# Dilated attention without sorted copies: TensorE reads queries and keys with a step

## The chip, the core and the metric

The kernel runs on one core of a Trainium2 chip. The metric is the device time of one execution in microseconds (us). The engines are TensorE (PE, with its weight loads shown apart as PEld), VectorE (DVE), ScalarE (ACT), GpSimd (POOL) and SyncE (SP), which issues most of the transfers. Each engine runs its own list of instructions in order, and semaphores order the lists against each other.

## What is computed

The reference is one layer of a decoder: an input projection, dilated sliding-window attention with 8 heads of 64 (mixer A), a gated linear recurrence (mixer B), and a merged output projection with a LayerNorm. The change touches the attention of the prompt, 2048 tokens. Cut to what matters:

```python
DILATED_CONFIGS = ((128, 1), (512, 4), (2048, 16))

def _dilated_prompt_cfg(q, k, v, rel_bias, window, dil):
    # positions of equal residue mod dil form a subsequence; on it the pattern
    # is a causal band of window // dil + 1 keys (129 for each of the three)
    L, W, BQ = T // dil, window // dil, ATTN_BLOCK          # BQ = 128
    a = a.reshape(B, L, dil, H, D).transpose(0, 2, 1, 3, 4) # for q, k and v
    kb = concatenate([previous block, own block])           # 256 keys a block of 128 queries
    ...
    s = einsum('...qhd,...khd->...hqk', q, k) * SCALE + bias
    p = exp(s - m); den = sum(p); out = p / den @ v
```

The three results of a head are merged later, weighted by their denominators.

## The kernel before

The kernel is a row of stages, each a block of its own: projections, the recurrence, `attention_prompt`, and `merge_and_project`. A stage begins on every engine when the one before has ended.

`attention_prompt` works through four groups `g` of two heads `x`. The transposed projection `projT` holds the queries and keys of a head as 64 rows of 2048 columns (one column a token). GpSimd loads these rows twice, into both halves of the 128 partitions of a tile of `raw`: `w = 0` is the queries, `w = 1` the keys (`load`, L1194). `split` then makes the operands of a product in reduced precision (`F32R`) whose rounding is made up for: `q2` holds the rounded queries in partitions 0 to 63 and their rest in 64 to 127 (cast L1204, subtraction L1208), `khi` the rounded keys in both halves, `klo` the rests of the keys (L1210). A score block is then two matmuls into the same PSUM tile: `q2` as weights, `khi` and then `klo` moving (L1326).

For a head there are three dilations `c`, `DILS = (1, 4, 16)`. Each has 16 blocks of 128 queries. A unit is two blocks (`y`), so a group has 48 units, `NU`, ordered by dilation, then head, then block. A block has 256 keys (`m = 2`, two matmuls of 256 moving columns) or, at the start of a residue's subsequence, 128 (`m = 1`): 1 block of 16 at dilation 1, 4 of 16 at dilation 4, all at dilation 16.

The blocks of dilation 4 and 16 want every fourth or sixteenth column. Before the change, GpSimd writes sorted copies for this (`sort`, L1219): the columns of `q2`, `khi`, `klo` are copied so that those of one residue lie side by side. There is one set of plain tiles and one of sorted tiles for both heads, and the sorted set holds first dilation 4 and then 16. GpSimd's order is: four splits of group g, the first loads of g + 1, the sorts of dilation 4, those of dilation 16 (each waits until TensorE has read the sorted tile of dilation 4 to its end), then the splits of g + 1, which wait in `split` for the plain tiles to be read.

TensorE's list for unit n is: the scores of n (L1326), the transposes of the probabilities of unit n - 2 (L1336), and the value products of unit n - 4 (L1350, two records for each matmul in full precision). VectorE turns scores into `a_prob` (L1262) and copies the transposes to `a_probT` (L1273). ScalarE takes the exponentials (L1287) and writes the outputs to `a_stage` (L1294). Scores have three PSUM tiles, so TensorE can be up to three units ahead. TensorE, VectorE and ScalarE run a loop of two passes with two groups each (`u` is the group in the pass). At the top of a pass TensorE does 14 products on the identity (`warm_up`, L1304). GpSimd's list was written out for all four groups. SyncE loads values and bias of a group two groups ahead and stores the results.

Of the kernel before, what the change touches and what calls it, by code (L numbers as in the profile page):

```python
# [11 lines left out]
F32 = mybir.dt.float32  # L12
F32R = mybir.dt.float32r
I32 = mybir.dt.int32
ALU = mybir.AluOpType
# [3 lines left out]
P = 128  # L19
D = 1024  # L20
KD = D // P
T = 2048
# [3 lines left out]
HA, DA = 8, 64  # L26
WA = HA * DA
NG = HA // 2
# [3 lines left out]
DILS = (1, 4, 16)  # L32
NC = len(DILS)
# [1040 lines left out]
def attention_prompt(nc, projT, projN, rep_p, ident_d, partials):  # L1074
# [12 lines left out]
                units.append((c, x, b))  # L1087
    NU = len(units)
    NGRP = NU // 4
    PER = NU // (2 * NC)  # L1090
    WARM = 14

    def block_keys(c, b):

        d = DILS[c]
        nj = NBK // d
        r, j = b // nj, b % nj
        q0 = P * b
        return (q0, q0 - P, 2) if j else (q0, q0, 1)

    def tiles(c, b0):

        out = []
        for y in range(2):
            n = block_keys(c, b0 + y)[2]
            out += [(y, b0 + y - n + 1 + m, 2 - n + m) for m in range(n)]
        return out

    def unit(n):

        return (n // NU, *units[n % NU])

    with ExitStack() as ctx:
        sb, ps, sem = region(ctx, nc)
        ident = sb("a_ident", [P, P])
        raw = sb("a_raw", [P, 2, T])
        plain = [sb(f"a_{n}", [P, 2, T], F32R) for n in ("q2", "khi", "klo")]
        sorted_ = [sb(f"a_{n}_sorted", [P, 2, T], F32R) for n in ("q2", "khi", "klo")]
        v = sb("a_v", [P, 2, NC, NBK, P])
        bias = sb("a_bias", [P, 2, 2, NC, 2 * P])  # L1120
        prob = sb("a_prob", [P, 4, 2, 2 * P])
# [5 lines left out]
        const, s_done, p_done, p_turn, e_done = (sem(f"a_{n}") for n in ("const", "s_done", "p_done", "p_turn", "e_done"))  # L1127
        t_done, pt_done, pv_done, o_out = (sem(f"a_{n}") for n in ("t_done", "pt_done", "pv_done", "o_out"))
        raw_landed = [sem(f"a_raw_landed{w}") for w in range(2)]
        hi_done, lo_done, sort_done = sem("a_hi_done"), sem("a_lo_done"), sem("a_sort_done")  # L1130
        bias_landed = [sem(f"a_bias_landed{u}") for u in range(2)]
        NLD = 6

        with nc.Block() as block:
# [54 lines left out]
            @block.gpsimd  # L1189
            def _(pool):  # L1190

                def load(g, x, w):
                    for half in range(2):
                        pool.dma_start(raw[half * DA:(half + 1) * DA, w], projT[w * NG + g, x * DA:(x + 1) * DA, 0:T]  # L1194
                                       ).then_inc(raw_landed[w], 16)

                def split(g, x, w):
                    item = 4 * g + 2 * x + w
                    pool.wait_ge(raw_landed[w], 32 * (2 * g + x + 1))
                    if g >= 1:  # L1200
                        pool.wait_ge(s_done, 2 * NU + NU * (g - 1) + PER * (x + 1))
                        pool.wait_ge(sort_done, 3 * (4 * (g - 1) + 2 + x + 1))
                    hi = plain[w][:, x]
                    nc.gpsimd.tensor_copy(hi, raw[:, w]).then_inc(hi_done, 1)  # L1204
                    pool.wait_ge(hi_done, item + 1)
                    if w == 0:
                        r = slice(DA, P)
                        nc.gpsimd.tensor_tensor(hi[r], raw[r, w], hi[r].bitcast(F32), ALU.subtract).then_inc(lo_done, 1)  # L1208
                    else:
                        nc.gpsimd.tensor_tensor(plain[2][:, x], raw[:, w], hi.bitcast(F32), ALU.subtract).then_inc(lo_done, 1)  # L1210
                    pool.wait_ge(lo_done, item + 1)

                def sort(g, c, x):
                    d = DILS[c]
                    before = NU * g + 2 * PER * c - PER * (1 - x) if c == 2 else NU * g - PER * (1 - x)
                    if before > 0:
                        pool.wait_ge(s_done, 2 * NU + before)
                    for src, dst in zip(plain, sorted_):
                        nc.gpsimd.tensor_copy(dst[:, x].rearrange("p (r m) -> p r m", r=d),  # L1219
                                                    src[:, x].bitcast(F32).rearrange("p (m r) -> p r m", r=d)  # L1220
                                              ).then_inc(sort_done, 1)

                for w in range(2):
                    load(0, 0, w)
                for g in range(NG):
                    for x in range(2):
                        for w in range(2):
                            split(g, x, w)
                            if x == 0:
                                load(g, 1, w)  # L1230
                    if g + 1 < NG:
                        for w in range(2):
                            load(g + 1, 0, w)
                    for c in (1, 2):
                        for x in range(2):
                            sort(g, c, x)

            def stage_slot(u, c):
                return (NC * u + c) % 2
# [58 lines left out]
            @block.tensor  # L1298
            def _(pe):
                def warm_up():  # L1300


                    for _ in range(WARM):
                        pe.matmul(t_ps[:, 0, 0:P], ident[:], ident[:], start=True, stop=True)  # L1304

                pe.wait_ge(const, 16)
                pe.sem_inc(t_done, 4)
                pe.sem_inc(pv_done, 3)
                pe.sem_inc(s_done, 2 * NU)
                with pe.Fori(0, NG // 2) as i:  # L1310
                    pe.wait_ge(pt_done, 2 * NU * i + 3)
                    pe.wait_ge(hi_done, 8 * i + 1)
                    warm_up()
                    for n in range(2 * NU + 4):
                        if n < 2 * NU:
                            u, c, x, b = unit(n)
                            if c == 0 and b == 0:
                                pe.wait_ge(lo_done, 8 * i + 4 * u + 2 * x + 2)
                            if c > 0 and b == 0:
                                pe.wait_ge(sort_done, 3 * (8 * i + 4 * u + 2 * (c - 1) + x + 1))  # L1320
                            q2, khi, klo = plain if c == 0 else sorted_
                            pe.wait_ge(p_done, 2 * NU * i + n + 1)
                            for y in range(2):
                                q0, k0, m = block_keys(c, b + y)
                                for a, k2 in enumerate((khi, klo)):
                                    mm = pe.matmul(s_ps[:, n % 3, y * 2 * P + (2 - m) * P:(y + 1) * 2 * P],  # L1326
                                                   q2[:, x, q0:q0 + P], k2[:, x, k0:k0 + m * P],
                                                   start=(a == 0), stop=(a == 1))
                            mm.then_inc(s_done, 1)
                        if 2 <= n < 2 * NU + 2:  # L1330
                            m = n - 2
                            _, c, x, b = unit(m)
                            pe.wait_ge(e_done, 2 * NU * i + m + 1)
                            pe.wait_ge(pt_done, 2 * NU * i + m + 1)
                            for a, (y, _, place) in enumerate(tiles(c, b)):
                                mm = pe.transpose(t_ps[:, m % 3, a * P:(a + 1) * P],  # L1336
                                                  prob[:, m % 4, y, place * P:(place + 1) * P], ident[:])
                            mm.then_inc(t_done, 1)
                        if n >= 4:
                            m = n - 4  # L1340
                            u, c, x, b = unit(m)
                            if m % NU == 0:
                                pe.wait_ge(landed[u], 16 * NLD * (i + 1))
                            pe.wait_ge(pt_done, 2 * NU * i + m + 4)
                            if m % 4 == 0:
                                pe.wait_ge(o_out, 2 * NGRP * i + m // 4 + 1)
                            ts = tiles(c, b)
                            for a, (y, vt, _) in enumerate(ts):
                                col = (2 * (m % 4) + y) * DA
                                mm = pe.matmul(o_ps[:, (m // 4) % 2, col:col + DA], probT[:, m % 3, a],  # L1350
                                               v[:, u, c, vt, x * DA:(x + 1) * DA],
                                               start=(a == 0 or ts[a - 1][0] != y),
                                               stop=(a == len(ts) - 1 or ts[a + 1][0] != y))
                            mm.then_inc(pv_done, 1)
# [375 lines left out]
```

## Time and profile before

| | |
|---|---|
| median of 3 runs | 1802.3 us (1800.33 to 1802.38) |
| profiled execution, own time | 1800.33 us |
| its span in the profile | 1798.5 us |
| TensorE busy | 1558.8 us, 87% of the span |
| VectorE busy | 785.5 us, 44% |
| ScalarE busy | 471.9 us, 26% |
| GpSimd busy | 375.1 us, 21% |
| mean granted clock of TensorE | 0.924 of full speed |
| attention stage, first split to last value product | 1168 to about 1515 us |

The span leaves out 1.8 us that lie around it in the execution's own time. Busy time counts what an engine executes, not what it waits for. TensorE's matmuls overlap in the profile, as the next one starts before the one before has drained: so the time that one costs is read from start to start, not from its duration. The granted clock is a share of 2.4 GHz; it stands at 1.00 or at 0.50 (1.2 GHz), and values between are mixtures within a window.

### The profile page before, as it was taken

The page shows a single profiled execution, that of the slowest core. Times are in us where ns is not written, and L with a number is a line of the kernel's source. Part 1 is how long each engine was busy: PE and PEld are TensorE (multiplying, and loading weights), DVE is VectorE, ACT ScalarE, POOL GpSimd, SP SyncE. Part 2 cuts the span into 40 slices and gives each one's busy share as a digit, 9 for nine tenths or more (in the row PEclk, how much of TensorE's full clock was granted, in tenths as well). Part 3 has the DMA queues.
Part 4 walks back from the last instruction along what each step waited for, and adds up shares of the span by engine and source line. Part 5 has one row for each costly group of instructions (what it writes and reads, how often), then busy time and mean ns, then how long its engine had stood idle before and what let it go on. Part 6 is the DMA issues. An engine that isn't in the chain of part 4 may idle for free. (4 is left out here: it accounts for less than half of the span.)

```text
span 1798.5 us, 26028 instructions
## 1 busy us (share of the span) xinstructions
PE 1558.8 (87%) x9834; PEld 1395.7 (78%) x9834; DVE 785.5 (44%) x2016; ACT 471.9 (26%) x1335; POOL 375.1 (21%) x229
## 2 busy tenths in 40 slices
PE   5799999996994999799989999469898896198997
PEld 4799999993783877577769999469898896177775
DVE  4100000004320213212117988237675674599995
ACT  3011111113000113222220122127675665322120
POOL 0000000000401001000000000088999893111111
PEclk9899999997996999899996999779999998599999
DMA  7978888877928468773720221392748323655641
GB/s 233 316 225 254 257 257 257 257 234 217 284 85 253 140 231 286 238 264 124 243 94 1 72 77 64 84 234 64 171 117 189 76 71 88 260 186 182 220 159 41
DMA packets 175149, 319.68 MB, mean 178 GB/s; under 512 B 14675, under 2 KB 114451, under 8 KB 168723
## 3 DMA queue, kind: packets, MB, share of 16 engines
q1 hardware_dynamic: 158892, 220.04, 38.0%
q10 hardware_dynamic: 9216, 66.85, 12.8%
q0 software_dynamic: 6928, 31.31, 6.7%
q8 instruction: 68, 1.11, 0.3%
q14 instruction: 45, 0.37, 0.1%
HBM read 255.01 MB, written 143.89 MB: 222 GB/s over the span
## 5 line engine op out<-in xcount | busy, mean ns | idle before, releaser
L221 PE MATMUL acc<-xhi,whi 128*128 128x424 f32 (+1 forms) x640 | 229.7, 359 | 33.6 <-DVE xlo L201 23.3
L706 PE MATMUL nacc<-nwhi,nxhi 128*128 128x512 f32 (+1 forms) x544 | 220.1, 405 | 35.7 <-DVE nxlo L474 26.9
L221 PE MATMUL acc<-xlo,whi 128*128 128x424 f32 (+1 forms) x640 | 228.8, 358 | 0.0
L221 PE MATMUL acc<-xhi,wlo 128*128 128x424 f32 (+1 forms) x640 | 228.4, 357 | 0.0
L706 PE MATMUL nacc<-nwlo,nxhi 128*128 128x512 f32 (+1 forms) x544 | 215.2, 396 | 0.0
L706 PE MATMUL nacc<-nwhi,nxlo 128*128 128x512 f32 (+1 forms) x544 | 215.0, 395 | 0.0
L1287 ACT ACTIVATE a_prob<-a_prob,a_stage 128x256 f32<-128x256 f32 (+1 forms) x384 | 174.2, 455 | 137.0 <-DVE a_stage L1262 133.3
L1262 DVE CUSTOM_DVE_ANT_0 a_prob<-a_s_ps,a_bias 128x256 f32<-128x256 f32 (+1 forms) x384 | 125.4, 364 | 142.9 <-PE a_s_ps L1326 142.1
L1350 PE MATMUL a_o_ps<-a_v,a_probT 128*128 128x64 f32 x1200 | 159.9, 272 | 9.0 <-DMA a_v<-projN 8.6
L1350 PEld LDWEIGHTS a_o_ps<-a_v,a_probT 128*128 128x128 f32 x1200 | 151.7, 195 | 11.6 <-issue 9.9
L472 DVE CAST nxhi<-spare 128x1024 fp32r<-128x1024 f32 (+1 forms) x34 | 24.9, 733 | 292.0 <-DMA spare<-in_xT 189.7
L706 PEld LDWEIGHTS nacc<-nwhi,nxhi 128*128 128x128 f32 (+1 forms) x544 | 102.2, 188 | 64.4 <-DVE nxlo L474 36.4
L221 PEld LDWEIGHTS acc<-xhi,whi 128*128 128x128 f32 x640 | 122.4, 191 | 36.9 <-issue 34.6
L193 DVE CAST whi<-wraw 128x1024 fp32r<-128x1024 f32 x16 | 11.1, 694 | 294.8 <-PE acc L221 252.4
L641 ACT ACTIVATE nstage<-nacc 128x512 f32<-128x512 f32 (+1 forms) x68 | 40.3, 597 | 329.2 <-PE nacc L706 329.2
L1018 PE MATMUL a_ps<-qd,kd 128*128 128x64 f32 x896 | 123.5, 302 | 2.1 <-DVE fd L952 1.5
L221 PEld LDWEIGHTS acc<-xlo,whi 128*128 128x128 f32 x640 | 122.6, 191 | 2.2
L221 PEld LDWEIGHTS acc<-xhi,wlo 128*128 128x128 f32 x640 | 122.4, 191 | 2.3
L236 ACT ACTIVATE stage<-acc 128x424 f32<-128x424 f32 (+1 forms) x80 | 41.7, 524 | 313.4 <-PE acc L221 313.3
L1018 PEld LDWEIGHTS a_ps<-qd,kd 128*128 128x128 f32 x896 | 121.2, 220 | 3.4 <-issue 3.3
L706 PEld LDWEIGHTS nacc<-nwhi,nxlo 128*128 128x128 f32 (+1 forms) x544 | 102.0, 187 | 24.7 <-issue 1.2
L706 PEld LDWEIGHTS nacc<-nwlo,nxhi 128*128 128x128 f32 (+1 forms) x544 | 102.4, 188 | 22.6 <-issue 1.0
(176 smaller groups left out, 2719.8 us busy)
## 6 DMA issues: line engine op xcount, KB each, us to landing
projT<-stage SPq DMA_DIRECT2D x16, 1056.0 KB, 4.8
out_kwin_s<-in_cache_kT ACTq DMA_DIRECT2D x8, 2048.0 KB, 13.8
spare<-in_xT SPq DMA_DIRECT2D x32, 512.0 KB, 7.5
projN<-nstage SPq DMA_DIRECT2D x32, 512.0 KB, 3.6
qg<-in_cache_kT SPq DMA_DIRECT2D x8, 2048.0 KB, 10.7
d_vlow<-in_cache_v SPq DMA_DIRECT2D x8, 2048.0 KB
a_raw<-projT POOLq DMA_DIRECT2D x32, 512.0 KB, 9.0
out_kwin_s<-in_cache_kT ACTq DMA_DIRECT2D x8, 2032.0 KB, 18.4
```

Of the source, the lines that this page charges most:

```text
L193: nc.vector.tensor_copy(whi[:, u], wraw[:, u]).then_inc(w_hi, 1)
L221: mm = pe.matmul(acc[:, j, 0:n], w[:, u, k], x[:, k, c0:c0 + n], start=(k == 0 and a == 0), stop=(k == KD - 1 and a == 2))
L236: nc.scalar.activation(stage[:, u, c0:c0 + n], acc[:, j, 0:n], func).then_inc(bank_free, 1)
L472: nc.vector.tensor_copy(xhi[:, u, :, 0:n], xraw[:, u, :, 0:n]).then_inc(x_hi, 1)
L641: nc.scalar.activation(stage[0:m, u, g * H:(g + 1) * H], acc[0:m, n % 2], ACT.Copy if j < NTL else ACT.Silu).then_inc(evacuated, 1)
L706: mm = pe.matmul(acc[0:m, n % 2], x[:, u, k, 0:m], w[:, k, g * H:(g + 1) * H], start=(k == 0 and b == 0), stop=(k == KD - 1 and b == 2))
L1018: mm = pe.matmul(a_ps[:, i % 3, a * CH // 2:(a + 1) * CH // 2].rearrange("p (n j) -> p n j", j=w), kd[:, u, h, t0:t0 + CH], late, start=Tr ...
L1262: ins = nc.vector.tensor_tensor_reduce(prob[:, n % 4, y, 2 * P - m:], s_ps[:, n % 3, y * 2 * P + 2 * P - m:(y + 1) * 2 * P], bias[:, u, x, ...
L1287: ins = nc.scalar.activation(pr, pr, ACT.Exp, bias=st[:, DA + 1:DA + 2], scale=-1.0, accum_out=st[:, DA:DA + 1])
L1350: mm = pe.matmul(o_ps[:, (m // 4) % 2, col:col + DA], probT[:, m % 3, a], v[:, u, c, vt, x * DA:(x + 1) * DA], start=(a == 0 or ts[a - 1][ ...
```

## The change

`sort` and the sorted tiles are gone. `q2`, `khi` and `klo` have the same size as plain and sorted together had, but as two buffers by group parity `u`. The scores of dilation `d` read their 128 queries and 128 or 256 keys from the plain tiles with a step of `d` elements (4 bytes each), as weights and as the moving operand. GpSimd's list becomes a loop of two passes as on the other engines. It loads one raw tile ahead, waits once a group until the scores of the group two before are done (`s_done`, which starts at 96, so groups 0 and 1 do not wait), and increments a semaphore, `split_turn`, that nothing waits for. TensorE waits for the splits alone, at the first unit of each head (`lo_done`). The numbers of matmuls, weight loads, and instructions on VectorE, ScalarE and SyncE stay as they were.

```diff
-    PER = NU // (2 * NC)
...
-        q0 = P * b
-        return (q0, q0 - P, 2) if j else (q0, q0, 1)
+        q0 = r + d * P * j
+        return (q0, q0 - d * P, 2) if j else (q0, q0, 1)
...
-        plain = [sb(f"a_{n}", [P, 2, T], F32R) for n in ("q2", "khi", "klo")]
-        sorted_ = [sb(f"a_{n}_sorted", [P, 2, T], F32R) for n in ("q2", "khi", "klo")]
+        q2, khi, klo = (sb(f"a_{n}", [P, 2, 2, T], F32R) for n in ("q2", "khi", "klo"))
...
-                def sort(g, c, x):
-                    d = DILS[c]
-                    before = NU * g + 2 * PER * c - PER * (1 - x) if c == 2 else NU * g - PER * (1 - x)
-                    if before > 0:
-                        pool.wait_ge(s_done, 2 * NU + before)
-                    for src, dst in zip(plain, sorted_):
-                        nc.gpsimd.tensor_copy(dst[:, x].rearrange("p (r m) -> p r m", r=d),
-                                                    src[:, x].bitcast(F32).rearrange("p (m r) -> p r m", r=d)
-                                              ).then_inc(sort_done, 1)
...
+                with pool.Fori(0, NG // 2) as i:
+                    for u in range(2):
+                        g = 2 * i + u
+                        load(g, 0, 0)
                         for x in range(2):
-                            sort(g, c, x)
+                            for w in range(2):
+                                item = 4 * g + 2 * x + w
+                                if (x, w) != (1, 1):
+                                    load(g, x + w, 1 - w)
+                                pool.wait_ge(raw_landed[w], 32 * (2 * g + x + 1))
+                                if x == 0 and w == 0:
+                                    pool.wait_ge(s_done, NU * (g + 1))
+                                pool.sem_inc(split_turn, 1)
+                                hi = (q2 if w == 0 else khi)[:, u, x]
+                                nc.gpsimd.tensor_copy(hi, raw[:, w]).then_inc(hi_done, 1)
...
+                            d = DILS[c]
                             if c == 0 and b == 0:
                                 pe.wait_ge(lo_done, 8 * i + 4 * u + 2 * x + 2)
-                            if c > 0 and b == 0:
-                                pe.wait_ge(sort_done, 3 * (8 * i + 4 * u + 2 * (c - 1) + x + 1))
-                            q2, khi, klo = plain if c == 0 else sorted_
...
+                                ks = slice(k0, k0 + d * (m * P - 1) + 1, d)
...
-                                                   q2[:, x, q0:q0 + P], k2[:, x, k0:k0 + m * P],
+                                                   q2[:, u, x, q0:q0 + d * (P - 1) + 1:d], k2[:, u, x, ks],
```

## Rows read from the trace of the kernel before

**Rows 1.** The page, busy tenths in 40 slices: TensorE and its clock.

```profile
PE   5799999996994999799989999469898896198997
...
PEclk9899999997996999899996999779999998599999
```

**Rows 2.** Waits, 1130 to 1520 us: total, times, longest, in us.

```profile
DVE a_prob L1262 <- PE a_s_ps L1326: 142.1, 181, 34.3
...
PE a_s_ps L1326 <- POOL a_klo L1210: 16.6, 3, 6.7
```

**Rows 3.** Timeline of TensorE at groups 1 and 3: start, duration, engine, line.

```profile
1266.33 0.56 PE L1350 MATMUL a_o_ps<-a_v,a_probT 128*128 128x64 f32 x4
1271.84 0.47 PE L1326 MATMUL a_s_ps<-a_khi,a_q 128*128 128x128 f32 x1 [4.95 <-POOL a_klo L1210]
...
1278.04 0.36 PE L1326 MATMUL a_s_ps<-a_khi,a_q 128*128 128x256 f32 x1
...
1279.40 0.36 PE L1326 MATMUL a_s_ps<-a_khi,a_q 128*128 128x256 f32 x1
...
1431.24 0.56 PE L1350 MATMUL a_o_ps<-a_v,a_probT 128*128 128x64 f32 x4
1436.72 0.47 PE L1326 MATMUL a_s_ps<-a_khi,a_q 128*128 128x128 f32 x1 [4.92 <-POOL a_klo L1210]
...
1442.44 0.36 PE L1326 MATMUL a_s_ps<-a_khi,a_q 128*128 128x256 f32 x1
```

**Rows 4.** Windows of 2 us: TensorE busy, granted clock, DMA.

```profile
1272.00:1274.00 2.00, 2.00 (x11) 0.50 0.53 78
...
1278.00:1280.00 2.00, 2.00 (x20) 1.00 0.04 8
```

**Rows 5.** Groups of instructions by shape, TensorE, whole span.

```profile
L1326 PE MATMUL a_s_ps<-a_khi_sorted,a_q_sorted 128*128 128x128 f32 x160 | 43.7, 294 | 0.0
...
L1326 PE MATMUL a_s_ps<-a_khi_sorted,a_q_sorted 128*128 128x256 f32 x96 | 30.0, 327 | 0.0
```

**Rows 6.** Timeline of TensorE, a unit of dilation 4 and one of 16.

```profile
1235.86 0.28 PE L1326 MATMUL a_s_ps<-a_klo_sorted,a_q_sorted 128*128 128x256 f32 x1
...
1236.21 0.60 PE L1336 MATMUL a_t_ps<-a_ident,a_prob 128*128 128x128 f32 x4
...
1237.47 0.31 PE L1326 MATMUL a_s_ps<-a_khi_sorted,a_q_sorted 128*128 128x128 f32 x1
...
1505.22 0.28 PE L1326 MATMUL a_s_ps<-a_klo_sorted,a_q_sorted 128*128 128x128 f32 x1
...
1505.55 0.41 PE L1336 MATMUL a_t_ps<-a_ident,a_prob 128*128 128x128 f32 x2
...
1506.19 0.31 PE L1326 MATMUL a_s_ps<-a_khi_sorted,a_q_sorted 128*128 128x128 f32 x1
```

**Rows 7.** The same, weight loads of eight value products.

```profile
1236.55 0.97 PEld L1350 LDWEIGHTS a_o_ps<-a_v,a_probT 128*128 128x128 f32 x8
```

**Rows 8.** Groups by shape, VectorE: contiguous products (L949), stepped ones (L952).

```profile
L949 DVE TENSOR_TENSOR qd<-qd,fd 128x512 f32<-128x512 f32 x56 | 38.7, 691 | 15.6 <-PE a_ps L1018 15.5
...
L952 DVE TENSOR_TENSOR fd<-fd 128x512 f32<-128x512 f32 x8 | 5.5, 693 | 0.3
L952 DVE TENSOR_TENSOR fd<-fd 128x256 f32<-128x256 f32 x8 | 5.0, 628 | 0.3
...
L952 DVE TENSOR_TENSOR fd<-fd 128x128 f32<-128x128 f32 x8 | 3.2, 396 | 0.3
```

**Rows 9.** Timeline of GpSimd, and the landing of the raw rows (median us).

```profile
1168.06 1.89 POOL L1204 CAST a_q<-a_raw 128x2048 fp32r<-128x2048 f32 x1 [9.07 <-DMA a_raw<-projT]
...
1204.75 3.99 POOL L1219 CAST a_q_sorted<-a_q 128x2048 fp32r<-128x2048 f32 x1
...
1246.26 3.75 POOL L1219 CAST a_q_sorted<-a_q 128x2048 fp32r<-128x2048 f32 x1 [2.08 <-PE a_s_ps L1326]
...
a_raw<-projT POOLq DMA_DIRECT2D x32, 512.0 KB, 9.0
```

More of the change, by code:

```diff
@@ L1129, in attention_prompt @@
         raw_landed = [sem(f"a_raw_landed{w}") for w in range(2)]
-        hi_done, lo_done, sort_done = sem("a_hi_done"), sem("a_lo_done"), sem("a_sort_done")
+        hi_done, lo_done, split_turn = sem("a_hi_done"), sem("a_lo_done"), sem("a_split_turn")
         bias_landed = [sem(f"a_bias_landed{u}") for u in range(2)]
@@ L1195, in load @@
                                        ).then_inc(raw_landed[w], 16)
[L1197 to L1211, printed above, removed]
@@ L1223, in _ @@
[L1223 to L1234, printed above, removed]
-                        for x in range(2):
-                            sort(g, c, x)
+                with pool.Fori(0, NG // 2) as i:
+                    for u in range(2):
+                        g = 2 * i + u
+                        load(g, 0, 0)
+                        for x in range(2):
+                            for w in range(2):
[8 more added lines that the diff above has]
+                                nc.gpsimd.tensor_copy(hi, raw[:, w]).then_inc(hi_done, 1)
+                                pool.wait_ge(hi_done, item + 1)
+                                if w == 0:
+                                    r = slice(DA, P)
+                                    nc.gpsimd.tensor_tensor(q2[r, u, x], raw[r, w], q2[r, u, x].bitcast(F32),
+                                                            ALU.subtract).then_inc(lo_done, 1)
+                                else:
+                                    nc.gpsimd.tensor_tensor(klo[:, u, x], raw[:, w], khi[:, u, x].bitcast(F32),
+                                                            ALU.subtract).then_inc(lo_done, 1)
+                                pool.wait_ge(lo_done, item + 1)
```

## The prediction

> **What bounds the kernel now.** I read the page by time first [rows 1]. Slices are 45 us; the attention stage is slices 27 to 34, from 1168 us (first split) to some 1515. TensorE is at 9 tenths or more in slices 28, 30 and 33 and at 8 in 29, 31 and 32, with the clock granted in full but for the start (7 in 26 and 27). So the stage goes at TensorE's pace, and what is left to gain are the dips. The chain of waits on the page is no help: it covers the merge stage at the end, which the change does not touch.
>
> Then the waits of the stage [rows 2]. VectorE waits 142 us for scores in 181 small pieces: it follows TensorE. TensorE waits for GpSimd's `a_klo` 16.6 us in three pieces. The first piece, 6.7 us, is the very first split after the loads; the other two are the starts of groups 1 and 3.
>
> The timeline there [rows 3]: the last value products of group 0 start at 1266.33, and four of them take 0.39 us, so TensorE is free at 1266.72. The first score of group 1 starts at 1271.84: 5.1 us idle. GpSimd is late because it sorts group 0 to the end, and only then may overwrite `plain`. After the pause the granted clock is 0.50, and 1.00 again in 1278 to 1280 [rows 4]: the two levels are 1.2 and 2.4 GHz. Group 3 has the same (1431.24 + 0.39 to 1436.72, 5.1 us).
>
> **What the change takes away.** The sort (48 casts) goes, and `q2`, `khi`, `klo` get a buffer for each of two groups. Group 1's splits follow directly on group 0's. Group 0's took from 1168.06 to the first sort at 1204.75, 37 us with all landings of the raw rows [rows 9]; group 1's will be done near 1242 and are wanted at 1267 or later. Groups 2 and 3 may be split once the scores of groups 0 and 1 are done, and each is wanted a whole group later. Two groups take 165 us (1271.84 to 1436.72 [rows 3]), so some 80 us stand against 37. The raw load of the next group is still issued ahead of that wait, for both tiles. I cost the loads, the added register work and the `split_turn` increment at nothing: they are on GpSimd, covered by those 25 to 40 us of lead. If that cover were gone, one landing would be 9.0 us [rows 9]. The start of the stage stays: the same loads and splits in the same order.
>
> Gain at group 1: 5.1 us of idle time, and the low clock. The three units from 1271.84 to 1278.04 took 6.20 us. The warm unit after them took 1.36 us (1278.04 to 1279.40 [rows 3]), with four transposes against their two, two and three at 0.11 us each; so warm they take 3 x 1.36 - 5 x 0.11 = 3.5 us, and 2.7 us are saved. Group 3: 5.1 us, and 5.72 - 3.5 = 2.2 us. Sum: 5.1 + 2.7 + 5.1 + 2.2 = **15.1 us** to gain, at most. Group 2 begins behind the loop's own drain and warm-up, where TensorE waits for no split: nothing there. The sorting itself, 48 casts of 3.75 to 3.99 us [rows 9], lies beside TensorE's work and is worth nothing more. If a pause stays after all, the change fails to do that part, and each is worth 7.3 to 7.8 us.
>
> **What the change adds.** For dilations 4 and 16, TensorE reads `q2` and `khi`/`klo` with a step of 4 or 16 elements, 16 or 64 bytes. No fresh instruction, but 512 matmuls with their 512 weight loads read otherwise: 192 of 256 columns and 320 of 128 (`khi` half of them in [rows 5], `klo` the same). They stand on the engine that sets the pace, so what they lose is lost in full.
>
> What they cost now [rows 6]: three spacings of 256 columns are 0.35 us, 0.117 each; of 128 columns 0.33 us, 0.110 each. At 2.4 GHz 256 columns are 0.107 us, so 0.011 is overhead. With 128 columns the weight load sets the spacing: eight loads for value products of 64 columns take 0.97 us from first start to last end [rows 7], also 0.11 to 0.12 each. A load of 128 columns thus takes some 0.107 us, 0.83 ns a column.
>
> No row shows TensorE reading with such a step. The two nearest are other engines on the same memory. VectorE's `fd` products [rows 8]: 512 elements at a step of 2 (8 bytes) take 693 ns, as long as the contiguous 512 (691 ns). At a step of 4 (16 bytes) 256 take 628 ns, and 128 at a step of 8 take 396 ns: (628 - 396) / 128 = 1.81 ns an element, against 1.04 for one VectorE element. GpSimd [rows 9]: the contiguous cast of 2048 takes 1.89 us, 0.92 ns an element; the sort casts take 3.99 us at a step of 4 and 3.75 at 16, 1.95 and 1.83 ns. So no price up to 8 bytes, a price from 16 on that hardly depends on the step. And two engines whose own rates differ (1.04 and 0.92 ns) come to one value, 1.8 ns, not to twice their own. That looks like one time for each new 16 bytes of memory. TensorE reads 16 contiguous bytes (four columns at 2.4 GHz) in 1.67 ns, so its path does at least that.
>
> From both sides: below, nothing, as its path may be wider; above, 1.83 ns a column. I take **1.67 ns a column** for both the moving side and the weight load, the rate of 16-byte pieces that TensorE itself shows, and the row of the other engines as its upper end. Then:
> - 256 columns: 0.427 + 0.011 = 0.438, less 0.117 = 0.321 us; x 192 = 61.6 us
> - 128 columns: 0.213 + 0.011 = 0.224, less 0.110 = 0.114 us; x 320 = 36.5 us (load and stream alike, side by side)
>
> Together 98.1 us lost. With 1.83 ns: 0.363 x 192 + 0.135 x 320 = 112.9 us.
>
> The Trainium skill ("SBUF — State Buffer", The DMA port swizzle) speaks against the change too: SBUF has lines of 16 bytes, at least two accesses to a line are wanted to hide its latency, and each one to a new line pays. The trace agrees for VectorE and GpSimd (693 ns at 8 bytes, 628 ns for half as many at 16). An estimate from that page's two accesses would be two element times for one, 0.83 ns a column; by it the change would cost 8 to 42 us, by the rows' fixed time 83.
>
> **Sum.** The profiled execution took 1800.3 us (its span 1798.5), 2.0 under the median 1802.3. 1800.3 + 98.1 - 15.1 = **1883 us**, 4.6% slower. With 1.83 ns: 1898.
>
> **Rivals.**
> 1. *The step halves TensorE's own rate* (0.83 ns a column) on the moving side alone, the load being that slow already: 256 columns 0.213 + 0.011 - 0.117 = 0.107 x 192 = 20.5; 128 columns 0.008 x 320 = 2.6; less 15.1: +8, 1808 us. For it: factors of about two in both engines' rows. Against: both came to the same absolute time. The page of the Trainium skill named above would make this of it.
> 2. *Half rate for the load too* (1.67 ns a column): both forms at 0.224: 20.5 + 36.5 - 15.1 = +42, 1842 us.
> 3. *TensorE does not pay* (the other side): its operands come over a wide enough path, and only the pauses go: 1800.3 - 15.1 = 1785 us. For it: TensorE's contiguous rate is far above the other engines'. Against: rows 8 and 9 show the price on the same memory. It decides below 15.1 / 512 = 29 ns lost a matmul.
> 4. *The clock falls as well*, as TensorE streams fewer columns in a given time. A strided unit's remaining work, 1.26 us at dilation 4 and 0.64 at 16 [rows 6], would double over 64 units each: up to 122 us more, some 2005 us. Against: the stretches where it is paced by weight loads run at 1.00 today.
>
> **Chances.** Forecast (a fixed time per 16 bytes) 0.50; rival 1, 0.16; rival 2, 0.17; rival 3, 0.12; rival 4, 0.05. The time is the forecast's, 1883. The range leaves out rivals 3 and 4 (0.17): from 1804 (rival 1, less some microseconds) to 1902 (1.83 ns, and a little). The likeliest case's own range is 1870 to 1902. A measurement of this kernel can tell about 0.2%, 3.6 us. Faster: rival 3, 0.12. Within: the low edge of rival 1, 0.05. Slower: the rest, 0.83.
>
> **What would show it.** Right: no pause of TensorE at the starts of groups 1 and 3, and the clock at 1.00 across them; scores of dilation 1 still 0.12 us apart; those of dilation 4 with 256 columns 0.43 to 0.48 apart and those of dilation 16 0.22 to 0.25, with the same price at either step; weight loads of `q2` about twice as far apart; VectorE's waits for `a_s_ps` up by some 80 us. The forecast is wrong if 256 strided columns come at 0.21 to 0.23 us (rivals 1 and 2, told apart by the 128-column spacing, 0.12 or 0.22), or at 0.12 (rival 3), or if the clock row falls below 1.00 in the middle of a group (rival 4).

## The result, and the profile after

| | median, us | range | ratio to before |
|---|---|---|---|
| before | 1801.62 | 1800.33 to 1802.38, 4 runs | |
| changed kernel | 1844.84 | 1841.70 to 1847.84, 4 runs | 1.0241, 95% interval 1.0222 to 1.0259 |

The change makes the kernel 43 us slower, 2.4%. The forecast said slower, and its range (1804 to 1902) holds the time, but its own number, 1883, does not come out: rival 2's does (1842 us). The profiled execution has a span of 1843.8 us against 1798.5, 45.3 more.

The page of the changed kernel, tenths in 40 slices of 46 us:

```profile
PE   4799999988994997999979998399999998099897
...
PEclk9899999997997999999977998699999999599999
```

TensorE stands at 9 tenths or more in all of slices 27 to 33, where [rows 1] has dips in 29, 31 and 32: no more idle time, and yet a longer stage. The waits of the stage (total, times, longest, in us), which answer to [rows 2]:

```profile
DVE a_prob L1244 <- PE a_s_ps L1307: 186.6, 184, 34.1
...
POOL a_q L1209 <- PE a_s_ps L1307: 85.2, 2, 50.8
...
PE a_s_ps L1307 <- POOL a_klo L1216: 6.8, 1, 6.8
```

TensorE waits for `a_klo` once, at the start of the stage, 6.8 us. The two pauses at groups 1 and 3 are gone. GpSimd now waits for TensorE instead (34 us and 51 us before the splits of groups 2 and 3), so it is as far ahead as forecast. VectorE waits 186.6 us for scores, 44.5 more: the time is lost on TensorE, in the scores.

TensorE in the changed kernel, group 0, the beginning and a unit of dilation 4 and of 16 (start, duration, engine, line), to be read beside [rows 6]:

```profile
1219.94 0.46 PE L1307 MATMUL a_s_ps<-a_khi,a_q 128*128 128x128 f32 x1
...
1222.31 0.58 PE L1307 MATMUL a_s_ps<-a_khi,a_q 128*128 128x256 f32 x1
1222.71 0.42 PE L1307 MATMUL a_s_ps<-a_klo,a_q 128*128 128x256 f32 x1
...
1223.42 0.62 PE L1317 MATMUL a_t_ps<-a_ident,a_prob 128*128 128x128 f32 x4
...
1255.84 0.44 PE L1307 MATMUL a_s_ps<-a_khi,a_q 128*128 128x128 f32 x1
...
1260.14 0.39 PE L1307 MATMUL a_s_ps<-a_klo,a_q 128*128 128x128 f32 x1
...
1260.79 0.40 PE L1317 MATMUL a_t_ps<-a_ident,a_prob 128*128 128x128 f32 x2
```

From 1222.71 to 1223.42 are three matmuls of 256 columns, 0.237 us each where it was 0.117. From 1260.14 to 1260.79 are three of 128 columns, 0.217 us each where it was 0.110. The first matmul of the unit of dilation 4, at 1222.31, is followed only after 0.40 us; in the kernel before that was 0.20. Weight loads of a unit of dilation 4, beside [rows 7]:

```profile
1240.17 0.31 PEld L1307 LDWEIGHTS a_s_ps<-a_khi,a_q 128*128 128x128 f32 x1
1240.39 0.33 PEld L1307 LDWEIGHTS a_s_ps<-a_klo,a_q 128*128 128x128 f32 x1
1240.62 0.34 PEld L1307 LDWEIGHTS a_s_ps<-a_khi,a_q 128*128 128x128 f32 x1
1240.86 0.34 PEld L1307 LDWEIGHTS a_s_ps<-a_klo,a_q 128*128 128x128 f32 x1
```

They start 0.22, 0.23 and 0.24 us apart. At the spacing of the matmuls in dilation 4, 0.235 us, that is 1.84 ns for each of the 128 columns. The end of group 0 and the start of group 1, beside [rows 3], and the clock there and in the middle of dilation 4, beside [rows 4]:

```profile
1281.46 0.56 PE L1331 MATMUL a_o_ps<-a_v,a_probT 128*128 128x64 f32 x4
1281.83 0.30 PE L1307 MATMUL a_s_ps<-a_khi,a_q 128*128 128x128 f32 x1
...
1283.04 0.36 PE L1307 MATMUL a_s_ps<-a_khi,a_q 128*128 128x256 f32 x1
```

```profile
1230.00:1240.00 10.00, 10.00 (x68) 1.00 0.96 211
...
1280.00:1282.00 2.00, 2.00 (x17) 1.00 0.00 0
1282.00:1284.00 2.00, 2.00 (x19) 1.00 0.00 0
```

The first score of group 1 follows its predecessor without a gap, at a granted clock of 1.00, and the unit after it starts 1.21 us later. The clock is 1.00 in every window of 10 us from 1210 to 1370 and from 1390 to 1560; between them lies the end of a pass of the loop.

Where the time went can be added up by stretches of group 0. In the trace of the kernel before, dilation 4 begins and ends at

```profile
1220.37 0.31 PE L1326 MATMUL a_s_ps<-a_khi_sorted,a_q_sorted 128*128 128x128 f32 x1
...
1247.28 0.31 PE L1326 MATMUL a_s_ps<-a_khi_sorted,a_q_sorted 128*128 128x128 f32 x1
```

and group 0 ends at 1266.72. So dilation 4 took 26.91 us and dilation 16 took 19.44. In the changed kernel they take 1255.84 - 1219.94 = 35.90 and 1281.83 - 1255.84 = 25.99. That is 8.99 and 6.55 us more, over four groups 36.0 and 26.2. Less the 15.1 us of the pauses: 47.1, against 45.3 in the spans.

### The profile page after: what moved, and what is told of

It reads as the page before. It is cut to its first block and busy times, and to the rows that moved or that the text cites. A ratio compares the mean times of both kernels' runs of the same rounds, so it can differ in the third digit from the quotient of the medians.

```text
span 1843.8 us, 26048 instructions
## 1 busy us (share of the span) xinstructions
PE 1616.0 (88%) x9834; PEld 1452.2 (79%) x9834; DVE 785.9 (43%) x2016; ACT 472.3 (26%) x1335; POOL 192.4 (10%) x181
## 5 line engine op out<-in xcount | busy, mean ns | idle before, releaser
L1244 DVE CUSTOM_DVE_ANT_0 a_prob<-a_s_ps,a_bias 128x256 f32<-128x256 f32 (+1 forms) x384 | 125.5, 364 | 187.4 <-PE a_s_ps L1307 186.6
L1307 PE MATMUL a_s_ps<-a_khi,a_q 128*128 128x256 f32 (+1 forms) x384 | 158.0, 418 | 6.8 <-POOL a_klo L1216 6.8
L1307 PE MATMUL a_s_ps<-a_klo,a_q 128*128 128x256 f32 (+1 forms) x384 | 139.8, 370 | 0.0
```

The source lines that it names most:

```text
L1244: ins = nc.vector.tensor_tensor_reduce(prob[:, n % 4, y, 2 * P - m:], s_ps[:, n % 3, y * 2 * P + 2 * P - m:(y + 1) * 2 * P], bias[:, u, x, ...
```

## The experiments

The runs without steps, with queries or keys stepped and with sorted queries share one set of runs of the kernel before (1803.41 us, 19 runs); that with steps of 2 and 3 and that with keys sorted once share another (1800.43 us, 11 runs). Three more were executed once, for their spacings.

**No step at all.** The changed kernel with contiguous reads:

```diff
-                                ks = slice(k0, k0 + d * (m * P - 1) + 1, d)
+                                qc = P * (b + y)
+                                kc = qc - P if m == 2 else qc
+                                ks = slice(kc, kc + m * P)
...
-                                                   q2[:, u, x, q0:q0 + d * (P - 1) + 1:d], k2[:, u, x, ks],
+                                                   q2[:, u, x, qc:qc + P], k2[:, u, x, ks],
```

> The changed kernel with queries and keys of dilation 4 and 16 read contiguously, from the wrong columns, so the gathering is left out; nothing else differs. It measures what the change gives back without what the stepped reads cost. If the pauses of TensorE at groups 1 and 3 and the low clock behind them were worth 15.1 us, it takes 1801.6 - 15.1 = 1786.5 us, and the stepped reads cost 1844.8 - 1786.5 = 58 us. If the sort hid nothing and the pauses were covered elsewhere, it takes 1801 and the reads cost 43.

Measured: 1787.94 us, ratio 0.9922 (0.9893 to 0.9951), 15.5 us faster. The gain was sized right, and the stepped reads cost 1844.84 - 1787.94 = 56.9 us. The two medians come from two sets of runs, in which the kernel before differs by 1.8 us.

**Only the queries stepped** (weight loads; keys contiguous, `ks = slice(kc, kc + m * P)`):

> The queries (weight loads) keep their step, the keys (moving) are read contiguously, so the keys of dilation 4 and 16 are the wrong ones. Theory A, the weight load alone sets the price (1.70 to 1.84 ns a column): spacings stay 0.235 and 0.218, and the time is that of the changed kernel, 1845 us. Theory B, load and stream share one path or add up: spacings fall toward 0.17 to 0.18, about 1815 us. Theory C, the moving side sets it: 1787 us.

Measured: 1839.69 us, ratio 1.0209 (1.0179 to 1.0238). A unit of dilation 4 in it:

```profile
1224.64 0.48 PE L1309 MATMUL a_s_ps<-a_khi,a_q 128*128 128x256 f32 x1
1224.96 0.40 PE L1309 MATMUL a_s_ps<-a_klo,a_q 128*128 128x256 f32 x1
...
1225.67 0.49 PE L1319 MATMUL a_t_ps<-a_ident,a_prob 128*128 128x128 f32 x3
```

From 1224.96 to 1225.67 are three matmuls, 0.237 us each; spacings stay at 0.235 for dilation 4 and 0.22 for 16. That is theory A but for 5 us: with both sides stepped the first matmul of a unit is followed by the second only after 0.40 us (1222.31 to 1222.71), with queries alone after 0.32 (1224.64 to 1224.96). 0.08 us in each of the 64 units of dilation 4 are 5 us.

**Only the keys stepped** (moving; queries contiguous, `q2[:, u, x, qc:qc + P]`):

> The keys (moving) keep their step, the queries (weights) are read contiguously and are the wrong ones. The forecast's 1.67 ns a moving column would give 0.438 us for 256 columns and 1884 us, and is already excluded by the changed kernel's 0.237. Half rate, 0.83 ns a column: 256 columns 0.224 us apart, 128 columns 0.118, and 1786.5 + 20.5 + 2.6 = 1810 us. No price at all on the moving side: 0.117 and 0.110 apart and 1787 us.

Measured: 1807.22 us, ratio 1.0027 (1.0013 to 1.0041). TensorE in that kernel, one unit with 256 columns and part of one with 128:

```profile
1229.89 0.41 PE L1309 MATMUL a_s_ps<-a_klo,a_q 128*128 128x256 f32 x1
1230.12 0.41 PE L1309 MATMUL a_s_ps<-a_khi,a_q 128*128 128x256 f32 x1
1230.36 0.42 PE L1309 MATMUL a_s_ps<-a_klo,a_q 128*128 128x256 f32 x1
1230.59 0.62 PE L1319 MATMUL a_t_ps<-a_ident,a_prob 128*128 128x128 f32 x4
...
1256.18 0.29 PE L1309 MATMUL a_s_ps<-a_klo,a_q 128*128 128x128 f32 x1
...
1256.52 0.40 PE L1319 MATMUL a_t_ps<-a_ident,a_prob 128*128 128x128 f32 x2
```

Three times 0.233 us for 256 columns, 0.91 ns a column, and 0.34 us for three of 128, 0.113 each. That is about half TensorE's own rate, and about half the price that the forecast took. The two parts, 51.8 and 19.3 us over the kernel without steps, add up to more than the 56.9 of both. Load and stream run side by side: the spacing of 256 columns is 0.233 us with the keys stepped, 0.235 with the queries, and 0.237 with both, not the sum.

**Queries sorted, keys stepped,** a full kernel. GpSimd sorts `q2` alone; `khi` and `klo` have two buffers:

```diff
...
+        khi, klo = (sb(f"a_{n}", [P, 2, 2, T], F32R) for n in ("khi", "klo"))
+        q2, qs = sb("a_q2", [P, 2, T], F32R), sb("a_q2_sorted", [P, 2, T], F32R)
...
+                                                   (qs if c else q2)[:, x, qc:qc + P], k2[:, u, x, ks],
...
```

> A full kernel: GpSimd sorts the queries alone (16 casts in place of 48), the keys are double-buffered by group and read with their step. If the weight load sets the price and moving columns are free, the pauses go and nothing is lost: 1787 us, faster than both. If moving columns go at half rate, 192 matmuls of 256 columns lose 0.107 us: 1810 us, slower than the kernel with three sorts and faster than the changed one.

Measured: 1808.73 us, ratio 1.0027 (1.0013 to 1.0041), as in the run before: half rate on the moving side (256 columns 0.233 us apart, 1229.48 to 1230.18 in its trace).

**Steps of 2 and 3 elements** on both sides:

```diff
+                                e = (1, 2, 3)[c]
+                                q0 = k0 = (b + y) * (T - 2 * e * P) // (NBK - 1)
+                                ks = slice(k0, k0 + e * (m * P - 1) + 1, e)
...
```

> The changed kernel with a step of 2 elements (8 bytes) at dilation 4 and of 3 elements (12 bytes) at dilation 16, for queries and keys alike; the blocks are the wrong ones, the numbers of columns the same. If each 16 bytes read anew is what costs, a step of 2 is free (spacings 0.118 and 0.111), and a step of 3, with three lines for four elements, costs part of the 64-byte price (128 columns between 0.11 and 0.22). If any step costs, dilation 4 stays at 0.235. Time by the first: 1788 plus up to 27 us; by the second: 1840 or more.

Measured: 1821.34 us, ratio 1.0101 (1.0074 to 1.0128), between the two. TensorE at dilation 4 (step 2):

```profile
1223.95 0.30 PE L1309 MATMUL a_s_ps<-a_klo,a_q 128*128 128x128 f32 x1
1224.07 0.41 PE L1309 MATMUL a_s_ps<-a_khi,a_q 128*128 128x256 f32 x1
1224.30 0.41 PE L1309 MATMUL a_s_ps<-a_klo,a_q 128*128 128x256 f32 x1
1224.53 0.62 PE L1319 MATMUL a_t_ps<-a_ident,a_prob 128*128 128x128 f32 x4
```

The 128-column matmul at 1223.95 is followed after 0.12 us, as if contiguous, but those of 256 columns after 0.23, as at a step of 4. Neither theory had this: at 8 bytes the load is free and the moving side pays in full. At dilation 16 (step 3) 128 columns stood 0.177 us apart (1259.77 to 1260.30 in its trace).

**Each side by itself at other steps.** The edit gives queries and keys a step of their own: `eq, e = (1, 1, 1)[c], (8, 2, 1)[c]` for the keys, and `(2, 3, 8)[c], (1, 1, 1)[c]` for the queries.

> Queries contiguous everywhere; keys (moving) at a step of 8 elements for dilation 1 and of 2 for dilation 4, contiguous for 16 (wrong blocks, same numbers). Read for spacings of 256 columns. If the moving side reads 8 bytes at a time (two columns) in some 0.9 ns, each step from 2 on costs the same: 0.233 at a step of 2 and of 8, as at 4 with stepped keys alone. If it reads 16-byte lines like the load, a step of 2 is free (0.118), and the 0.23 seen at a step of 2 with both sides stepped came from the load.

> Keys contiguous everywhere; queries (weight loads) at a step of 2 for dilation 1, 3 for dilation 4 and 8 for dilation 16 (wrong blocks, same numbers). If a load pays 1.84 ns for each new line of 16 bytes and nothing within one: 0.118 for 256 columns at a step of 2 (two columns a line), 128 x 1.84 x 3/4 = 0.177 at a step of 3, and 0.22 to 0.235 at 8. If a load pays for any step, as the moving side may: 0.235 at a step of 2 and 3 as well.

One execution each: 1819.5 and 1833.2 us. Keys at a step of 8, then of 2 (256 columns, three spacings in each pair of rows):

```profile
1212.75 0.39 PE L1310 MATMUL a_s_ps<-a_klo,a_q 128*128 128x256 f32 x1
...
1213.41 0.62 PE L1320 MATMUL a_t_ps<-a_ident,a_prob 128*128 128x128 f32 x4
...
1239.21 0.41 PE L1310 MATMUL a_s_ps<-a_klo,a_q 128*128 128x256 f32 x1
...
1239.90 0.62 PE L1320 MATMUL a_t_ps<-a_ident,a_prob 128*128 128x128 f32 x4
```

0.22 us at a step of 8 and 0.23 at a step of 2: on the moving side the steps tried with 256 columns, 2, 4 and 8, cost about the same, 0.86 to 0.91 ns a column. Queries at a step of 2, 3 and 8 (three spacings in each pair):

```profile
1213.50 0.28 PE L1310 MATMUL a_s_ps<-a_klo,a_q 128*128 128x256 f32 x1
...
1213.86 0.60 PE L1320 MATMUL a_t_ps<-a_ident,a_prob 128*128 128x128 f32 x4
...
1232.21 0.34 PE L1310 MATMUL a_s_ps<-a_klo,a_q 128*128 128x256 f32 x1
...
1232.74 0.60 PE L1320 MATMUL a_t_ps<-a_ident,a_prob 128*128 128x128 f32 x4
...
1262.65 0.40 PE L1310 MATMUL a_s_ps<-a_klo,a_q 128*128 128x128 f32 x1
...
1263.37 0.40 PE L1320 MATMUL a_t_ps<-a_ident,a_prob 128*128 128x128 f32 x2
```

0.12, 0.177 and 0.24 us. At 128 columns, a step of 3 touches three new pieces of 16 bytes for four columns: 128 x 3/4 x 1.84 ns = 0.177, the measured value. A step of 2 touches 64 such pieces, 0.118 us by the same price, which is no more than the spacing without a step. So the load's price goes by the new 16 bytes, 1.7 to 1.9 ns each.

**The step at the low clock:** `e = (4, 8, 1)[c]` for both sides, so that group 0 starts with stepped reads.

> Dilation 1 is read with a step of 4, dilation 4 with a step of 8, dilation 16 contiguously (wrong blocks, same numbers). Read for spacings, not for time. Group 0 starts at a granted clock of 0.50: if the price is a fixed time in the memory (1.84 ns a loaded column, as in VectorE's row), a spacing there stays 0.235; if it is counted in TensorE's own cycles, it doubles to 0.47. And 256 columns at a step of 8 show whether the step beyond 16 bytes matters with both sides stepped: 0.22 to 0.235 for a load-bound spacing.

One execution, 1859.0 us. The window (TensorE busy, granted clock, DMA) and the matmuls in it:

```profile
1184.00:1186.00 2.00, 2.00 (x10) 0.50 1.11 189
```

```profile
1184.34 0.42 PE L1309 MATMUL a_s_ps<-a_klo,a_q 128*128 128x256 f32 x1
1184.58 0.42 PE L1309 MATMUL a_s_ps<-a_khi,a_q 128*128 128x256 f32 x1
...
1185.76 0.42 PE L1309 MATMUL a_s_ps<-a_klo,a_q 128*128 128x256 f32 x1
1186.00 0.42 PE L1309 MATMUL a_s_ps<-a_khi,a_q 128*128 128x256 f32 x1
```

From 1184.34 to 1186.00 are seven matmuls of 256 columns at a clock of 0.50, 0.237 us each, the same as at 1.00. Neither side's price doubled, so it is a fixed time and not a number of TensorE's cycles. Later in the trace, at a clock of 1.00, a step of 8 on both sides gave 0.24 us (1236.06 to 1236.78, three spacings).

The same matmuls without a step, in the kernel before, at the same low clock:

```profile
1184.00:1186.00 2.00, 1.79 (x9) 0.50 1.20 254
```

```profile
1183.57 0.41 PE L1326 MATMUL a_s_ps<-a_khi,a_q 128*128 128x256 f32 x1
...
1184.85 0.41 PE L1326 MATMUL a_s_ps<-a_khi,a_q 128*128 128x256 f32 x1
```

These are six spacings of 0.213 us. At 0.50 the step thus adds 0.024 us to a matmul, where at 1.00 it adds 0.12: the fixed time lies beside TensorE's own, and only what goes beyond it is lost.

**Keys sorted once, queries twice,** a full kernel built on these prices. Sorting by residue of 4 also brings the columns of dilation 16 to a step of 4. So `khi` and `klo` are sorted once a group (8 casts a group in place of 12), the stepped operand is a moving one of 128 columns, and the plain keys are free after dilation 1, early enough for the next group's splits. GpSimd's list is put in a new order for this, with the key splits of the next group ahead of the last sorts:

```diff
...
+                                if c == 2:
+                                    k0 = (b + y) % 4 * (T // 4) + (b + y) // 4
+                                    ks = slice(k0, k0 + 4 * (P - 1) + 1, 4)
+                                else:
+                                    ks = slice(q0 - P * (m - 1), q0 + P)
...
```

> A full kernel: queries are sorted for both dilations, keys once, by residue of 4; dilation 16 reads the keys of that tile with a step of 4 as the moving operand of 128 columns, which the load hides (0.115 against 0.111 in the run with stepped keys). The plain keys are free after dilation 1, so the splits of the next group come early and the pauses go, with single buffers as before. By half rate on the moving side and a load that stays contiguous: 1788 + 256 x 0.005 = 1790 us, 0.7% faster than before. By a fixed time of 1.67 ns a moving column: 1788 + 256 x 0.114 = 1817 us. If the splits still come late: above 1795.

Measured: 1785.74 us (6 runs), ratio 0.9919 (0.9897 to 0.9940): 0.8% faster than before, and 4 us below the first of the three expected times. The end of group 0 in it:

```profile
1265.07 0.30 PE L1359 MATMUL a_s_ps<-a_klo_sorted,a_q_sorted 128*128 128x128 f32 x1
...
1265.43 0.40 PE L1369 MATMUL a_t_ps<-a_ident,a_prob 128*128 128x128 f32 x2
1265.67 0.56 PE L1383 MATMUL a_o_ps<-a_v,a_probT 128*128 128x64 f32 x4
1266.03 0.31 PE L1359 MATMUL a_s_ps<-a_khi,a_q 128*128 128x128 f32 x1
```

Three 128-column matmuls with stepped keys take 0.36 us, 0.12 each, and group 1 follows without a pause. TensorE waits for `a_klo` only once in it, at the start of the stage (6.4 us).

## Why the prediction was right or wrong

**What bounds the stage: right.** VectorE's added waits for scores (44.5 us) are nearly all of the longer span (45.3 us), and the shapes of TensorE's work did not change. The forecast had some 80 us for these waits, which follows from the price that it took. Its 181 pieces are not all small: one is 34.3 us [rows 2]. The changed kernel has the same one (34.1), so the difference does not rest on it.

**The gain, 15.1 us: right.** Both pauses and the low clock behind them went. The kernel without steps is 15.5 us faster than before (14.0 by the spans). In the changed kernel GpSimd had the lead that was forecast: it waits 34 and 51 us for TensorE.

**The weight load at 1.67 ns a column, 1.83 as the upper end: right, at the upper end at a step of 4.** Measured 1.84 at a step of 4, just above that end, and 1.70 at 16. The argument for a fixed time, from VectorE and GpSimd coming to the same 1.8 ns [rows 8, 9], holds for the load: at half the clock the spacing did not change. The term for 128 columns, 320 x 0.114 = 36.5 us, stands: dilation 16 lost 26.2 us where 256 x 0.114 = 29.2 was forecast. The forecast had the same price at either step; a step of 4 cost 8% more than one of 16.

**The moving side at 1.67 ns a column: wrong.** This is the step that failed: the sum took one price for load and stream, and with it 0.438 us for 256 columns, 0.321 us lost on each, 61.6 us in all. Measured, 256 moving columns at a step of 4 need 0.233 us (keys alone stepped), 0.91 ns a column, and with both sides stepped the spacing is 0.237, the load's own. 192 x (0.237 - 0.117) = 23.0 us in place of 61.6; with that alone changed, the forecast's sum reads 1800.3 + 23.0 + 36.5 - 15.1 = 1844.7 us. That it meets 1844.84 so closely is in part luck. Dilation 4 lost 36.0 us, where these terms give 23.0 + 64 x 0.114 = 30.3, since the first spacing of a unit grew by 0.20 us and not by 0.12; dilation 16 lost 3.0 us less than its term. The rows of the two other engines did not say which of TensorE's two reads they resemble. It is the load. The range held the time because it took in rivals 1 and 2; the range of the likeliest case, 1870 to 1902, did not.

**Rival 2 gave the right time by another reason.** It took both reads at half TensorE's own rate. In numbers that is close (0.224 against 0.237 and 0.217). But a rate in TensorE's cycles would have doubled the spacing at the low clock, and it stayed at 0.237; and if any step halved the load's rate, a step of 2 would have cost as much as one of 4, and it was free.

**Rival 1** is what the run with stepped keys shows (forecast 1808, measured 1807); what it leaves out is the price of the load. **Rival 3** is excluded by 56.9 us lost, **rival 4** by the clock, 1.00 in the middle of dilation 4 as in the windows across the end of group 0.

The rule on 16-byte lines in the Trainium skill ("SBUF — State Buffer", The DMA port swizzle), two accesses to a line or a penalty, fits the load: a step of 2 is free and one of 3 pays by the line (0.177 us). It does not fit the moving side as measured here, where a step of 2, with two columns in each 16 bytes, cost as much as one of 8 (0.23 and 0.22 us); there the measurement decides.

What stays open is why the moving side pays from a step of 2 on. A guess that no run tests is that it fetches two neighbouring columns (8 bytes) at a time, in 0.83 ns when contiguous and some 0.9 when not; that would give the spacings without a step and at steps of 2, 4 and 8. Nor does a run say why the load pays less at a step of 16 (0.218 us) than at 4 and 8 (0.235 and 0.24).

## What to carry to other kernels

At the full clock, and for the shapes run here, price a strided TensorE operand by its side: as weights, by the number of new 16-byte pieces (1.7 to 1.9 ns each, so 128 fp32 columns at a step of 4 or more double the load); as the moving operand, 0.9 ns a column from a step of 2 on, which is next to nothing at 128 columns, as the load hides it (0.113 to 0.12 us against 0.110), and a doubling at 256. At half the clock the step cost almost nothing (0.237 against 0.213 us). So sort what is loaded as weights, and leave the stride on a narrow moving operand. A rate borrowed from another engine needs a check of which read it stands for, and the two parts of a change (here 57 us lost and 15 gained) are worth timing apart, since the better kernel keeps one and drops the other.

## What the runs showed of the hardware

- A stepped read costs a fixed time at both clock levels: with both sides stepped, matmuls of 256 columns start 0.237 us apart at a granted clock of 0.50 and of 1.00 (1.2 and 2.4 GHz). Without a step it is 0.213 and 0.117.
- A step of 4 elements is dearer than one of 16: loads 0.235 against 0.218 us, as GpSimd's sort casts (3.99 against 3.75 us, [rows 9]). A step of 8 in the load gave 0.24.
- Load and moving read overlap: stepped together they cost 56.9 us, one by one 51.8 and 19.3.
